# A two-block transformer kernel: order of the first chunk, and a third buffer for the convolution's diagonals with filling products

## The edit

Beginning: ScalarE splits weight slot 1 after chunk 0 and no longer ahead of it; VectorE splits slot 0 after the dot products of chunk 0 and slot 1 after those of chunk 1, and no longer both after chunk 1; GpSimd subtracts for L one chunk behind the multiplication, and no longer two. Convolution: DG has three buffers and not two; the diagonals of the last two chunks are written one step earlier; TensorE does 7 products on an unused bank ahead of its wait for the last chunk's shifted copies. Attention: TensorE does 4 products on an unused bank ahead of the waits of heads 2 and 3. The results of these products are not used.

```diff
-        DG = at("DG", A + 36, [P, 2, QUADS + 1, P])
-        HS = at("HS", A + 41, [P, 3, 4, HSW])
+        DG = at("DG", A + 36, [P, 3, QUADS + 1, P])
+        HS = at("HS", A + 43.5, [P, 3, 4, HSW])
...
                 nc.gpsimd.tensor_tensor(XN[:, m, :], X[:, m, :], RSTD, ALU.mult).then_inc(t_ready, 1)
-                if m >= 2:
-                    first_lo(m - 2)
-            first_lo(KC - 2)
+                if m >= 1:
+                    first_lo(m - 1)
             first_lo(KC - 1)
...
+            def idle(ps, x, n):
+
+                for _ in range(n):
+                    nc.tensor.matmul(ps, TRIR[:, 0:P], x, start=True, stop=True, skip_group_check=True)
+
             def taps(m):
 
-                p = m % 2
+                p = m % 3
                 pe.wait_ge(dg_ready, m + 1)
-                pe.wait_ge(hs_in[m % 3], 16 * TAPS * (m // 3 + 1))
                 if m == KC - 1:
                     pe.wait_ge(cm_done, 1)
-                elif m == KC - 2:
+                    idle(PS[:, 7, :], H[:, 0, :], 7)
+                pe.wait_ge(hs_in[m % 3], 16 * TAPS * (m // 3 + 1))
+                if m == KC - 2:
                     pe.wait_ge(bank_free, GROUP0["pw1"] + KC)
-                elif m:
+                elif m and m < KC - 1:
                     pe.wait_ge(cv_ready, m)
...
                 if h == 1:
                     pe.wait_ge(tok_free, 1)
+                if h in (2, 3):
+                    idle(PS[:, 7, :], KS[:, 0, :], 4)
                 if h >= 2:
                     pe.wait_ge(a_ready, h - 1)
...
             split_hi(Step(0), 1, 0)
-            split_hi(Step(0), 1, 1)
 
             for m in range(KC):
+                if m == 1:
+                    split_hi(Step(0), 1, 1)
...
             def diagonals(m):
-                if m >= 2:
-                    act.wait_ge(cp_ps, m - 1)
+                if m >= 3:
+                    act.wait_ge(cp_ps, m - 2)
                 for q in range(QUADS + (m == KC - 1)):
                     for g in range(4):
-                        ins = a(DG[:, m % 2, q, 32 * g:32 * g + 32], I32[:], ACT.Identity,
+                        ins = a(DG[:, m % 3, q, 32 * g:32 * g + 32], I32[:], ACT.Identity,
...
                 if m == KC - 1:
                     whole_square(KC - 3)
-                    diagonals(KC - 1)
                     whole_square(KC - 2)
...
-                if m < KC - 2:
+                if m < KC - 1:
                     diagonals(m + 1)
...
                 dot(ADA[m][:, 1], ADAV[:, m:m + 1], col("b_ada", m), 1.0).then_inc(ada_ready, 1)
-                if m == 1:
-                    split_lo(Step(0), 1, 0)
-                    split_lo(Step(0), 1, 1)
+                if m < 2:
+                    split_lo(Step(0), 1, m)
```

## The computation

```python
ada = silu(c) @ w_ada + b_ada                      # c: one row of 1024
shift, scale, gate = split(ada, 3)
h = rmsnorm(x, norm_w) * (1 + scale) + shift       # start of the first block
proj = h @ w_in
...
def conformer_conv(x, ...):
    a, g = split(x @ pw1_w + pw1_b, 2)
    h = a * sigmoid(g)
    h = causal_dwconv(h, dw_w, dw_b)               # depthwise, 31 taps
    h = silu(layer_norm(h, ln_g, ln_b))
    return h @ pw2_w + pw2_b
...
# stick-breaking attention, 16 heads of 64
z = q @ k.T * scale
log_1m = where(mask, log_sigmoid(-z), 0)
rev = cumsum(log_1m, reverse=True)
a = where(mask, exp(log_sigmoid(z) + rev - log_1m), 0)
out = a @ v
```

## The kernel as it stood

| what | before |
| --- | --- |
| median of 3 runs | 1966.12 us |
| the profiled execution | 1966.78 us |
| its span | 1965.1 us |
| PE busy | 1897.3 us (97%) |
| DVE / ACT / POOL busy | 54% / 38% / 9% |
| mean granted clock of TensorE | 0.993 |
| chain that ended last | PE 90%, ACT 4%, DVE 3% |
| PE idle until POOL had written L, first chunk | 12.1 us, once |
| PE idle until ACT had written DG, last chunk | 3.5 us, once |

### Profiler output for the unedited kernel

The page is one execution under the profiler, slowest core; times in us unless marked ns, Lnnn a source line. Parts: engine busy times, 40 slices in busy tenths (PEclk is TensorE's granted clock), DMA queues, the critical chain, the costliest instruction groups (busy, mean ns, idle before and its releaser), DMA issues.

```text
span 1965.1 us, 23104 instructions
## 1 busy us (share of the span) xinstructions
PE 1897.3 (97%) x9228; PEld 1528.7 (78%) x9228; DVE 1057.9 (54%) x1277; ACT 755.2 (38%) x979; POOL 173.0 (9%) x123
## 2 busy tenths in 40 slices
PE   5999999999999997999999999999999999999997
PEld 3767788877788765888888888788778788888886
DVE  6874343246435878745555533543676545555434
ACT  5533332244323546442222222643673522222223
POOL 5500000000001445110000000200000200000001
PEclk8999999999999999999999999999999999999999
DMA  9211232211132444122222233231102122222321
GB/s 397 86 65 44 86 107 88 105 62 47 65 107 86 131 132 140 65 86 87 105 88 104 91 116 108 71 104 68 44 1 97 65 88 105 89 103 90 125 87 63
DMA packets 31054, 186.48 MB, mean 95 GB/s; under 512 B 3329, under 2 KB 5505, under 8 KB 10498
## 3 DMA queue, kind: packets, MB, share of 16 engines
q1 hardware_dynamic: 29392, 175.96, 26.2%
q10 hardware_dynamic: 1586, 9.44, 1.2%
HBM read 174.64 MB, written 2.10 MB: 90 GB/s over the span
## 4 chain that ended last, share of the span: by engine, by line
PE 90%; ACT 4%; DVE 3%; issue 1%; POOL 1%; DMA 1%; ACTq 0%; POOLq 0%; DVEq 0%
PE PS L599 25%; PE PS L601 25%; PE PS L600 25%; PE PS L1148 2%; PE PS L669 1%; PE PS L667 1%; PE PS L668 1%; PE PS L1031 1%; PE PS L961 1%; DMA RAW<-w 1%; ACT X L1566 1%; PE PS L980 1%; PE PS L1119 1%; PE PS L1122 1%; ACT WH L1194 1%
## 5 line engine op out<-in xcount | busy, mean ns | idle before, releaser
L599 PE MATMUL PS<-H,WH 128*128 128x512 f32 (+1 forms) x1616 | 623.8, 386 | 25.8 <-POOL L L497 12.1
L601 PE MATMUL PS<-H,WL 128*128 128x512 f32 (+1 forms) x1616 | 616.6, 382 | 0.0
L600 PE MATMUL PS<-L,WH 128*128 128x512 f32 (+1 forms) x1616 | 616.4, 381 | 0.0
L1764 DVE TENSOR_TENSOR WL<-RAW,WH 128x2048 fp32r<-128x2048 f32 x135 | 310.8, 2303 | 267.2 <-ACT WH L1194 262.9
L599 PEld LDWEIGHTS PS<-H,WH 128*128 128x128 f32 x1616 | 304.5, 188 | 97.6 <-POOL L L497 13.7
L1194 ACT ACTIVATE WH<-RAW 128x2048 fp32r<-128x2048 f32 x143 | 272.8, 1909 | 226.5 <-PE PS L601 186.3
L601 PEld LDWEIGHTS PS<-H,WL 128*128 128x128 f32 x1616 | 304.3, 188 | 58.8
L600 PEld LDWEIGHTS PS<-L,WH 128*128 128x128 f32 x1616 | 304.5, 188 | 56.7 <-issue 0.2
L460 POOL TENSOR_TENSOR L<-X,H 128x512 fp32r<-128x512 f32 x32 | 46.6, 1465 | 1290.5 <-ACT H L1568 737.6
L1637 ACT ACTIVATE TT<-TT 128x512 f32<-128x512 f32 x44 | 27.8, 632 | 310.3 <-DVE TT L2453 310.3
L599 PE MATMUL PS<-FH,WH 128*128 128x512 f32 (+1 forms) x376 | 142.8, 380 | 0.0
(11 more groups left out here) (354 smaller groups left out, 2479.1 us busy)
## 6 DMA issues: line engine op xcount, KB each, us to landing
RAW<-w SPq DMA_DIRECT2D x148, 1024.0 KB, 4.9
HS<-HC SPq DMA_DIRECT2D x32, 264.0 KB, 5.0
ADA<-w_ada ACTq DMA_DIRECT2D x4, 1024.0 KB, 24.7
ADA<-w_ada SPq DMA_DIRECT2D x4, 1024.0 KB, 23.4
GA<-w_gate SPq DMA_DIRECT2D x1, 4096.0 KB, 19.6
PWR<-w_ple ACTq DMA_DIRECT2D x2, 1024.0 KB, 4.9
out<-X SPq DMA_DIRECT2D x8, 256.0 KB, 2.2
X<-x_t SPq DMA_DIRECT2D x2, 512.0 KB, 7.0
```

What stands on the lines that cost most here:

```text
L599: nc.tensor.matmul(ps, wh, xh, start=start, stop=False, skip_group_check=skip)
L600: nc.tensor.matmul(ps, wh, xl, start=False, stop=False, skip_group_check=skip)
L601: return nc.tensor.matmul(ps, wl, xh, start=False, stop=stop, skip_group_check=skip)
L1764: v.tensor_tensor(WL[:, p], RAW[:, p], WH[:, p].bitcast(F32), ALU.subtract).then_inc(w_lo, 1)
```

## On the chip

New time over old: 0.9987, so close to no change.

The median of 19 runs is 1964.74 us (1962.77 to 1967.25), against 1967.12 us for 19 runs of the kernel before (1964.3 to 1971.51). The ratio is 0.9987, with a 95% interval of 0.9981 to 0.9993: the change makes the kernel faster by 2.6 us of 1967, the interval reaching from 1.4 to 3.7 us. The forecast was 1961.2 us, with a range of 1959.6 to 1963.6, and a gain of 4.9 us.

The account below looks back on a forecast made before the run. PE was busy for 97% of the span, so only its standing still or lower clock could be won: 1966.1 - 4.2 - 1.0 = 1960.9 us, taken as 1961.2 for possible gaps between chunks; range 1959.6 to 1963.6.

Parts of the forecast that it names:

- The first chunk's term: Start of the gemm: chunk 0's low part ends near 23.3 us, PE starts there, later work follows; -4.2 us.
- the forecast's step that PE follows the chunks without gaps: Start of the gemm: a chunk's 12 products take 2.7 us at full clock, chunks come every 2.5 us.
- The convolution's term: Wait before the last taps: third buffer readies diagonals early, the copy lands at about 753.8 us; -1.0 us.
- The attention's term: Second attention: four products take 0.9 us and fit in the 1.33 us wait, clock already 1.00; 0 us.

## Looking back

### Why the prediction was wrong

The forecast gain was 4.9 us, the measured one 2.4 us between the medians. The main cause of the measured gain is the new order at the beginning. Ten executions were traced: before, after, and eight of variants with parts of the change taken out or products put in. In the seven traces that have it, VectorE's first convolution of the gemm's result starts at 47.58 us on average (47.00 to 48.17), in the three that don't at 50.77 us: 3.2 us. Of that 2.6 us are left at the taps of the conformer convolution (741.66 against 744.29), which is the size of the measured gain. In the profiled pair this is nearly all there is: 3.64 us at the first convolution, 3.5 us at the end of the span.

**The first chunk's term, forecast 4.2 us, measured 3.2 us and 2.6 us later on.** The mechanism was right: PE had waited for the low part of chunk 0, and splitting the first weight slots in another order brings it earlier. It was forecast for 23.3 and PE started at 23.03 (22.25 to 22.50 in the other traces); slot 1's low part was forecast for 26.1 and came at 26.5. What was mis-sized is what an early start is worth. The term moved all of PE's work forward by the same 4.2 us, which holds only if the clock rises as long after the first product as it did before. It rose 5.2 to 6.0 us after it in the three traces with the old order, and 3.9 to 9.6 us after it with the new one. On average PE starts 5.0 us earlier (22.49 against 27.44), but in six of seven traces it runs at 1.2 GHz until 29.5 to 32.1 us, near the 33 us of the old order. Those products go at half speed, and 3.2 of the 5.0 us are left. In the seventh trace, the profiled one, the clock was up at 26.9 us; there PE overtook the chunks, and the forecast's step that PE follows the chunks without gaps failed: it waited 1.02 us for the third chunk. The Trainium skill says in "TensorE: Matmul & The Clock Gate", section "What's actually happening", that the number of slow products at a kernel's start differs from run to run of one kernel; the two traces of the kernel with the new order alone agree, with 9.6 us of slow products in one and 7.1 us in the other.

**Given back between 85 and 100 us, not forecast.** In six of the seven traces with the new order the granted clock there is 0.89, in all three with the old one 1.00, though PE waits 2.0 to 2.1 us for VectorE there in both. It costs 0.7 us of the way from the first convolution to the taps (693.4 to 693.7 us at 1.00, 694.0 to 694.4 at 0.89). Why the new order meets it is not settled.

**The convolution's term, forecast 1.0 us, measured none.** The last taps are TensorE's products for the last chunk of the convolution; they had waited 3.48 us for their diagonal matrices. The step was that with a third buffer for these the last taps start when the last shifted copy of the chunk lands, 5.1 us after its issue, and that the seven filling products in the wait cost nothing. The first half is right: without the filling products, and with the third buffer, the last taps came 9.70 us after the taps two chunks earlier, against 10.55 before, 0.85 us sooner. The second half failed: with the products the copy landed after 5.6 to 6.5 us, and the last taps came 10.0 to 10.9 us after the earlier ones, 10.6 on average of four traces. A weight load issued behind the copy was the rival for this delay; with it held back until the copy had landed, the copy still took 6.3 us and the last taps came after 10.67 us.

**What the forecast had no term for: the wait itself can lower the clock.** The sum took the last taps to run at the same clock before and after; around them the one trace of before has a granted clock of 1.00, but that is not a property of the code. Of the five traces without filling products four show a lower clock in the last taps (a granted clock of 0.50 to 0.84 somewhere between 751 and 760), of the five with them none. In three of those four, with two buffers, the next matrix product, pw2, began 1.7 to 2.95 us later after the taps than in the undisturbed trace before; in the fourth, with three, 0.55 us later. How often it happens these traces do not tell: the executions of those three took 1.4 to 4.1 us more than the medians of the runs timed with them. So the filling's use is a steady clock, and the third buffer's is a shorter wait, and the times show nothing that one adds to the other: with beginning and filling the kernel ran at 0.9986 (0.9977 to 0.9994), with beginning and third buffer at 0.9988 (0.9979 to 0.9997), with all three at 0.9987. The beginning alone gave 0.9999 (0.9991 to 1.0008) once and 0.9990 (0.9982 to 0.9999) again; the convolution and attention parts alone 0.9998 (0.9990 to 1.0007). In the two traces of the beginning alone the lower clock took back 2.95 and 1.7 us there, as it did 2.6 us in one trace of the old order, and 0.4 to 0.55 us more behind it in all three, where the granted clock of 1250 to 1260 us was 0.83. That this is why the beginning alone measured less than the whole change is argued and not shown, as the intervals of its second timing and of the whole change overlap.

**The attention's term, forecast 0, was right.** The term was for four filling products in each of two waits of the second attention. From the second attention's first scores to the end it is 595.4 us with and without its products.

**The reference point.** My sum started from 1966.1 us, the median of three runs; 19 runs have 1967.12. Of the 3.5 us by which the forecast was too low, 1.0 us is this and 2.5 us are the gain (4.9 forecast, 2.4 measured between the medians): by the traces 1.6 us up to the taps (4.2 against 2.6) and about the 1.0 us of the convolution.

What stays open: the fastest runs of the kernel before took 1963.8 us, 3 us less than its profiled execution. No trace caught one. If their gemm starts at the full clock, the new order is worth less in them, which would pull the measured gain below that of the traces.

### What to carry to other kernels

A start of TensorE that is moved forward counts at the rate of the clock that it meets: here 5.0 us earlier were worth 3.2 us, so price the first products at 0.63 us rather than 0.39 us unless several executions show the higher clock. A wait of TensorE like the one of 3.5 us ahead of the last chunk's taps should be priced with a chance of a lower clock behind it, read from more than one trace; shortening the wait (1.0 us less of it) and filling it with unused products brought the same time here, 0.9988 and 0.9986, and the filling delayed the transfer that the engine waited for. Where one kernel's runs spread by several us and the parts are worth 1 us each, landmarks in traces separate them and medians do not.

### What the runs showed of the hardware that was not expected

- Seven filling products of 128x512 on TensorE, in 1.9 us between the issue and the landing of a copy from SBUF to SBUF, went with a landing 0.3 to 1.4 us later: 5.6 to 6.5 us in five traces, 5.1 to 5.3 us in five without. Neither a weight load of 1 MB behind the copy nor the third buffer accounts for it (6.3 us with the load held back, 5.3 us with the third buffer and no filling). By what path the products do it was not found.
- The same wait of 3.48 us ahead of the same taps left the granted clock at 1.00 in one trace and brought it to 0.50 to 0.84 in three others for the stretch behind it (755 to 760 us).
- A wait of 2.0 to 2.1 us for VectorE left the granted clock of 85 to 100 us at 1.00 in four traces and went with 0.89 in six. Around waits of up to 1.8 us near 1250 us it was 1.00 in five traces and 0.83 in the other five, and there it cost 0.2 to 0.6 us.
